# Attention heads with fewer gathered rows between them, later slots for the gate jobs, and softmax shares applied by a product with a diagonal

**Profiler page.** One profiled execution on the slowest core, in us unless ns is written; L12 is line 12 of the kernel. 1 busy time (PEld: TensorE's weight loads), 2 busy tenths in 40 slices (PEclk: granted clock), 3 DMA queues, 4 the chain that ended last, 5 costly groups with the idle time before them and its releaser, 6 DMA issues.

```text
span 3639.4 us, 38736 instructions
## 1 busy us (share of the span) xinstructions
PE 3386.8 (93%) x12726; PEld 2089.9 (57%) x12726; DVE 2616.5 (72%) x6009; ACT 858.6 (24%) x2206; POOL 1688.6 (46%) x1361
## 2 busy tenths in 40 slices
PE   6897889999899999999988969899997999999998
PEld 2454456889788444444435444478886964444443
DVE  0378887898976866666545798689988767656666
ACT  1214311147642000000021160111676310000000
POOL 2035465444632555566300653554455226556661
PEclk9897999999999999999989989999998999999999
DMA  8967688999999999999874865899999999999994
GB/s 342 339 218 278 203 321 317 379 371 369 408 389 381 392 414 413 399 414 413 350 264 160 334 216 205 309 386 378 358 382 408 381 369 409 414 413 396 412 414 169
DMA packets 413479, 1263.52 MB, mean 347 GB/s; under 512 B 35216, under 2 KB 139152, under 8 KB 370272
## 3 DMA queue, kind: packets, MB, share of 16 engines
q0 software_dynamic: 192000, 721.61, 51.2%
q1 hardware_dynamic: 171296, 514.20, 37.0%
q10 hardware_dynamic: 49984, 25.23, 2.3%
HBM read 1174.07 MB, written 86.84 MB: 346 GB/s over the span
## 4 chain that ended last, share of the span: by engine, by line
PE 64%; DVE 14%; DMA 11%; POOL 4%; issue 3%; ACT 2%; SPq 1%; ACTq 0%; DVEq 0%; POOLq 0%
PE P L1006 23%; PE P L978 12%; PE V L1006 6%; PE O L1006 6%; POOL ring L689 4%; PE P L775 4%; DVE late L1368 4%; DMA gate_d<-hT 3%; PE T L990 3%; PE P L952 3%; PE P L758 2%; DMA ring<-in_w_mod_dram 2%; DVE ring L1350 2%; DMA ring<-in_peer_u_dram,eidx 2%; DMA acts_d<-late 1%
## 5 line engine op out<-in xcount | busy, mean ns | idle before, releaser
L689 POOL DMA_INDIRECT ring<-in_peer_u_dram,eidx x768 | 985.4, 1283 | 1002.5 <-DVE ring L1350 639.4
L1350 DVE SCALAR_TENSOR_TENSOR ring<-ring,h 128x1024 f32<-128x1024 f32 x768 | 917.3, 1222 | 157.8 <-DMA ring<-in_peer_u_dram,eidx 153.2
L689 POOL DMA_INDIRECT ring<-in_peer_v_dram,eidx x512 | 663.7, 1296 | 646.3 <-DVE late L1368 391.0
L978 PE MATMUL P<-hT,w_ring 128*128 128x256 f32 x4096 | 922.4, 384 | 0.0
L1006 PE MATMUL P<-w_ring,area 128*128 128x512 f32 x2048 | 920.0, 592 | 1.8 <-issue 1.5
L978 PEld LDWEIGHTS P<-hT,w_ring 128*128 128x128 f32 x4096 | 778.9, 193 | 103.0
L1006 PEld LDWEIGHTS P<-w_ring,area 128*128 128x128 f32 x2048 | 388.7, 190 | 492.2 <-issue 492.2
L1368 DVE SCALAR_TENSOR_TENSOR late<-ring,dots,late 128x1024 f32<-128x1024 f32 x254 | 327.2, 1288 | 44.2 <-DMA ring<-in_peer_v_dram,eidx 30.0
L1368 DVE SCALAR_TENSOR_TENSOR h<-ring,dots,h 128x1024 f32<-128x1024 f32 x254 | 325.6, 1282 | 17.5 <-DMA ring<-in_peer_v_dram,eidx 1.7
L1006 PE MATMUL V<-w_ring,qT 128*128 128x512 f32 x512 | 261.4, 592 | 0.0
L1006 PE MATMUL O<-w_ring,qT 128*128 128x512 f32 x512 | 261.4, 592 | 0.0
(11 more groups left out here) (234 smaller groups left out, 3265.8 us busy)
## 6 DMA issues: line engine op xcount, KB each, us to landing
w_ring<-in_peer_uT_dram SPq DMA_DIRECT2D x128, 1024.0 KB, 8.6
w_ring<-in_peer_vB_dram SPq DMA_DIRECT2D x128, 1024.0 KB, 8.1
ring<-in_w_mod_dram POOLq DMA_DIRECT2D x48, 1024.0 KB, 8.5
w_ring<-in_peer_wq_dram SPq DMA_DIRECT2D x64, 512.0 KB, 6.3
h<-acts_d SPq DMA_DIRECT2D x64, 512.0 KB, 10.1
w_ring<-in_w_in_dram SPq DMA_DIRECT2D x48, 512.0 KB, 4.9
area<-gate_d SPq DMA_DIRECT2D x16, 1536.0 KB, 14.6
hT<-gate_d SPq DMA_DIRECT2D x16, 1536.0 KB, 14.8
```

The costliest lines, as they stand in the source:

```text
L689: pool.indirect_dma_start(out=ring[:, b, :], out_offset=None, in_=tables["uv".index(phase)], in_offset=bass.IndirectOffsetOnAxis(ap=eidx[: ...
L978: mm = pe.matmul(out[:, 0:TOKENS], w[:, c * P:(c + 1) * P], hT[:, c, TOKENS:2 * TOKENS], start=c == 0, stop=c == DC - 1)
L1350: dve.scalar_tensor_tensor(ring[:, b, :], ring[:, b, :], 1.0, h2[:, k, :], ALU.mult, ALU.mult, accum_out=dots[:, k, row:row + 1]).then_inc ...
```

**Timings so far.**

| | before |
|---|---|
| median of 3 executions | 3628.84 us |
| lowest to highest | 3628.4 to 3639.44 us |
| the profiled execution's own time | 3641.2 us |
| its span in the trace | 3639.4 us |
| PE busy | 3386.8 us (93%) |
| DVE busy | 2616.5 us (72%) |
| ACT busy | 858.6 us (24%) |
| POOL busy | 1688.6 us (46%) |

**Reference program.**

```python
def sink_probs(logits, sink):
    s = broadcast(sink, logits.shape[:-1] + (1,))
    p = softmax(concatenate([s, logits], axis=-1), axis=-1)
    return p[..., 1:]

def latent_attention(q, k, v, k_ctx, v_ctx, sink):        # 8 query heads, 2 key heads, 4 tiles
    ...
    p = sink_probs(concatenate([lb, lc], axis=-1), sink)  # up to 512 keys for a tile
    return pb @ vb + pc @ v_ctx

def peer(h, w_q, key1, key2, u_tab, v_tab):
    ...                                                   # top 16 of 256 pairs for 8 heads
    a = einsum('thkd,td->thk', u_tab[ib], xb)             # 128 slots for a token
    w = gelu(a) * gb
    return einsum('thk,thkd->td', w, v_tab[ib])

for l in range(2):
    mixing sub-layer, post-norm, peer sub-layer, post-norm
```

**Patch.**

- In the latent attention loop one gathered row follows the heads at places 0, 1, 2, 3, 4 and 7 of a tile, where ten rows stood in a tile before. The rows taken out stand elsewhere: 40 in place of 36 ahead of attention, 10 in place of 8 behind it, 6 in place of 4 at each of five key columns in the queries.
- VectorE adds the sink and takes the reciprocal for two heads at once, in every second step.
- ScalarE no longer multiplies the exponentials (up to 512 columns) by the reciprocal. It multiplies the 128 x 128 identity by it, into one of four buffers, and TensorE's transpose of the exponentials becomes a product with that diagonal matrix. ScalarE does two diagonals in one step and two copies from PSUM in the next.
- The slots of tiles 3, 4 and 1 are taken after blocks 48, 79 and 102 in place of 43, 75 and 101, and the gate chunks are spread over blocks from there.
- The gate jobs go round four PSUM banks in place of two, and each accumulator of the last sweep is waited for right before its first product.
- ScalarE's gelu of the prompt tile's dots stands behind query column 9 in place of ahead of 7, and three exponentials of the search stand at later blocks.

```diff
--- before.py
+++ after.py
@@ -59,9 +59,13 @@
 OH_AHEAD = OH_BUFS - 1
 ACT_SIDE = QUAD - 1
 PV_EARLY = 72
-IN_ROWS = 36
+IN_ROWS = 40
+HEAD_ROWS = (0, 1, 2, 3, 4, 7)
+BEFORE_OUT = 10
+COLUMN_ROWS = 6
 OUT_ROWS = 2
 QUERY_ROWS = 52
+PROMPT_GELU = 9
 PV_LATE = 100
 V_DONE = KEYS - 1
 
@@ -107,7 +111,7 @@
 
 
 
-SLOT_BLOCKS = {43: 3, 75: 4, 101: 1}
+SLOT_BLOCKS = {48: 3, 79: 4, 102: 1}
 
 SEARCH_CHUNKS = 22
 
@@ -117,8 +121,8 @@
 def chunk_block(k, q):
 
     if k == 3:
-        return 47 + q if q < SEARCH_CHUNKS else 70 + (q - SEARCH_CHUNKS) // 2
-    first, blocks = {4: (77, 23), 1: (103, 16)}[k]
+        return 52 + q if q < SEARCH_CHUNKS else 74 + (q - SEARCH_CHUNKS) // 2
+    first, blocks = {4: (81, 21), 1: (104, 16)}[k]
     return first + blocks * q // CHUNKS
 
 
@@ -154,6 +158,7 @@
 
 PLACED = [[stage_of(part)[0] for part in range(SUBS)].count(place) for place in range(3)]
 ACC = ["P0", "P1", "P2", "P3", "O", "V"]
+GATE_BANKS = ["T0", "V", "T1", "O"]
 ROWS = [("u", 0, 0, SLOTS), ("v", 0, 0, PV_EARLY), ("u", 1, 0, SLOTS), ("v", 0, PV_EARLY, PV_LATE),
         ("v", 0, PV_LATE, SLOTS), ("u", 2, 0, SLOTS),
         ("v", 2, 0, SLOTS)]
@@ -251,7 +256,7 @@
             if n == 0:
                 jobs += modulation("turned")
     for job in u_order():
-        jobs.append((job, {"u": f"P{job[1] % 4}", "slT": "O", "g": f"T{job[-1] % 2}"}[job[0]]))
+        jobs.append((job, {"u": f"P{job[1] % 4}", "slT": "O", "g": GATE_BANKS[job[-1] % len(GATE_BANKS)]}[job[0]]))
     jobs += [(("acc", t, half), ACC[2 * t + half]) for t in range(len(V_DENSE)) for half in range(2)]
     return jobs
 
@@ -376,6 +381,8 @@
         cand = probs[:, 0, :].rearrange("p (h n) -> p h n", h=PH)
         work = sb("work", [P, D])
         exps = [probs[:, 0, :], probs[:, 1, :], work[:, 0:512], work[:, 512:1024]]
+        diags = [best[:, 0:PH, :].rearrange("p h j -> p (h j)"), best[:, PH:2 * PH, :].rearrange("p h j -> p (h j)"),
+                 ixf[:, 0:PH, :].rearrange("p h j -> p (h j)"), ixf[:, PH:2 * PH, :].rearrange("p h j -> p (h j)")]
         apart = work[:, :].rearrange("p (h i j) -> p h i j", h=4, i=TOPK)
         acc = {0: late[:, 1024:2048], 2: h2[:, 1, :]}
         top = sb("top", [P, PH, TOPK])
@@ -856,7 +863,8 @@
                         out = begin(job)
                         pe.wait_ge(share_ready, l * (TILES * HEADS) + (GROUPS[g][t] * HEADS + h + 1))
                         for i in range(len(blocks(t)) if g == "S" else 1):
-                            mm = pe.transpose(out[:, i * P:(i + 1) * P], exps[h % 4][:, i * P:(i + 1) * P], ident[:])
+                            mm = pe.matmul(out[:, i * P:(i + 1) * P], exps[h % 4][:, i * P:(i + 1) * P], diags[h % 4],
+                                           start=True, stop=True)
                         finish(mm, job)
                         if n % 2:
                             for ahead in heads[n + AHEAD:n + AHEAD + 2]:
@@ -992,9 +1000,6 @@
                     finish(mm, job)
 
 
-                for t in range(len(V_DENSE)):
-                    for half in range(2):
-                        begin(("acc", t, half))
                 for b, t in dense_tail():
                     if t == 0:
                         pe.wait_ge(block_full[b // 2 % (WR // 2)], 16 * (l * (KEYS * 2 // WR) + KEYS // WR + b // WR + 1))
@@ -1003,6 +1008,8 @@
                         pe.wait_ge(wdot_ready, l * KEYS + b + 1)
                     w = wexp_T[:, b % 4, t * P:(t + 1) * P] if t < len(U_DENSE) else wdot_T[:, b % 4, :]
                     for half in range(2):
+                        if b == 0:
+                            begin(("acc", t, half))
                         mm = pe.matmul(bank[ACC[2 * t + half]][:, :], w, uv_ring[:, b // 2 % (WR // 2), b % 2, half * 512:(half + 1) * 512],
                                        start=b == 0, stop=b == KEYS - 1)
                         if b == KEYS - 1:
@@ -1080,14 +1087,11 @@
                             act.activation(exps[h % 4][:, 0:hi_col - lo_col], exps[h % 4][:, 0:hi_col - lo_col], ACT.Exp,
                                            scale=-1.0, bias=negmax[:, k % 2, h:h + 1], accum_out=rsum[:, k % 2, h:h + 1]
                                            ).then_inc(probs_done, 1)
-                        if 0 < n <= len(heads):
-                            t, h = heads[n - 1]
+                        for t, h in heads[n - 2:n] if n and n % 2 == 0 else []:
                             lo_col, hi_col = mask_cols(g, t)
-                            act.wait_ge(den_ready, l * (TILES * HEADS) + (GROUPS[g][t] * HEADS + h + 1))
-                            act.activation(exps[h % 4][:, 0:hi_col - lo_col], exps[h % 4][:, 0:hi_col - lo_col], ACT.Copy,
-                                           scale=den[:, h:h + 1]).then_inc(share_ready, 1)
-                        if n > 1:
-                            t, h = heads[n - 2]
+                            act.wait_ge(den_ready, (l * (TILES * HEADS) + GROUPS[g][t] * HEADS + h) // 2 + 1)
+                            act.activation(diags[h % 4], ident[:], ACT.Copy, scale=den[:, h:h + 1]).then_inc(share_ready, 1)
+                        for t, h in heads[n - 3:n - 1] if n > 1 and n % 2 else []:
                             lo_col, hi_col = mask_cols(g, t)
                             job = ("pT", g, t, h)
                             kv, col = divmod(head_at(h), HEADS // KV)
@@ -1146,8 +1150,6 @@
                                            ready(job)[:, :].rearrange("p (c n) -> p c n", c=4), ACT.Copy
                                            ).then_inc(emptied[BANK[job]], 1)
                     for j in range(2 * PH + 1):
-                        if g == "S" and j == 7:
-                            gelu_dots(0)
                         if j < 2 * PH:
 
                             job = ("query", g, j)
@@ -1165,6 +1167,8 @@
                                            ACT.Copy).then_inc(emptied[BANK[job]], 1)
                             if j == 4:
                                 modulation("turned")
+                        if g == "S" and j == PROMPT_GELU:
+                            gelu_dots(0)
 
                 def scaled_hots(k, q):
 
@@ -1188,11 +1192,11 @@
                                         16 * (l * (BATCHES // ACT_BUFS) + b // 2 // ACT_BUFS))
                         act.activation(act_st[b // 2 % ACT_BUFS][:, b % 2, :], ready(job)[:, 0:TOKENS], ACT.Gelu_apprx_tanh
                                        ).then_inc(emptied[BANK[job]], 1)
-                        if b == 18:
+                        if b == 24:
                             top_softmax(1)
-                        if b == 41:
+                        if b == 46:
                             top_softmax(3)
-                        if b == 65:
+                        if b == 70:
                             top_softmax(4)
                         if b == 100:
                             gelu_dots(1)
@@ -1636,10 +1640,11 @@
                     def shares(t, h):
                         k = GROUPS[g][t]
                         n = l * (TILES * HEADS) + (k * HEADS + h + 1)
+                        pair = slice(h - 1, h + 1)
                         dve.wait_ge(sink_exp, n)
                         dve.wait_ge(probs_done, n)
-                        link(dve.tensor_tensor(den[:, h:h + 1], esink[:, h:h + 1], rsum[:, k % 2, h:h + 1], ALU.add))
-                        dve.reciprocal(den[:, h:h + 1], den[:, h:h + 1]).then_inc(den_ready, 1)
+                        link(dve.tensor_tensor(den[:, pair], esink[:, pair], rsum[:, k % 2, pair], ALU.add))
+                        dve.reciprocal(den[:, pair], den[:, pair]).then_inc(den_ready, 1)
 
                     if g == "P":
                         link(dve.tensor_scalar(sink[:], sink[:], -1.0, None, ALU.mult))
@@ -1654,7 +1659,7 @@
                                                            mask[:, lo_col:hi_col],
                                                            -HD ** -0.5, sink[:, head_at(h):head_at(h) + 1], ALU.add, ALU.min,
                                                            negmax[:, k % 2, h:h + 1]), job)
-                        if n:
+                        if n and n % 2 == 0:
                             shares(*heads[n - 1])
                         if n < len(heads):
                             if n == 2:
@@ -1670,8 +1675,8 @@
                                                        out[:, :].rearrange("p (s d) -> p s d", d=HD),
                                                        bsT[:].unsqueeze(2).to_broadcast([P, SGG, HD]), ALU.add))
                                 empty(dve.tensor_tensor(su[:, t, :], su[:, t, :], tmp[:], ALU.mult), job)
-                            if g == "S":
-                                prompt_rows(2 if h in (2, 5) else 1)
+                            if g == "S" and h in HEAD_ROWS:
+                                prompt_rows(1)
 
                 def residual(g, n, t):
 
@@ -1711,7 +1716,7 @@
```

(6 more changed lines are left out.)

**After the run.** The edit hardly moved the run time (+0.3%).

The changed kernel takes 3644.41 us (median of 16 executions, 3635.74 to 3649.75) where the kernel before takes 3635.23 us (median of 16). The ratio is 1.003 with a 95% interval of 1.0019 to 1.0041: slower by 0.3%, 9 us between the medians. (One execution of the kernel before took 12390.76 us; it is in that median and not in the ratio.) The forecast was 3601 us and faster.

What follows compares the result with a forecast made beforehand. VectorE was taken to pace latent attention, busy 125.06 of 145 us. Heads 8 us, banks 6 us and slots 2 us made 16 us per layer, less 2 us for query rows: 28 us, 3629 to 3601 us, range 3568 to 3634.

Steps and rivals of the forecast that it cites:

- eight microseconds gained in the heads of each layer: Latent attention: a pair of heads would cycle in 6 to 6.5 us against 6.5 us now, gaining 8 us per layer.
- VectorE's relief: Latent attention: 16 fewer gathered rows save 20 us, paired shares about 5 us, returned rows cost 5 us: 20 us net per layer.
- The rival in the prediction: Latent heads: pair cycle costs 0.9 us more per pair, 15 us per layer, eating the gates' gain: about 3645 us; slower 0.11.
- The product costs what the transpose does: Latent heads, TensorE: the product with the diagonal should cost what the transpose does, a float32 matmul of 0.35 us.
- The rows ahead of attention: Before latent attention: four rows come back there and delay the first head, estimated at 5 us.
- Four banks and later slots: Gates: four banks save say 6 us of TensorE's 14.2 us wait, later slots 2 us of a 4.2 us wait.
- The queries: Query stage: the rows moved there cost some 2 us per layer.

**Why the prediction was wrong.**

**The main cause.** The change puts the softmax steps of the latent heads into pairs, and this order costs 29 us: with it alone undone, the changed kernel takes 3615.46 us instead of 3644.41 us (ratios to the kernel before 0.9948 and 1.003). The order and not the product with the diagonal is what costs: in pairs the kernel takes 3644.41 us with the product and 3644.02 us with the scaling and the transposes put back, and head by head 3615.46 us with the product and 3616.20 us without. VectorE was given less to do in attention (100 us busy instead of 125 us in the same window), but the time turned into a new wait. TensorE takes the scores of heads n+3 and n+4 behind the products of head n, where n is odd. Head by head, the products of head n-1 are done while ScalarE still works on head n. In pairs, both heads' diagonals come late and together, so both heads' products stand ahead of the next scores, and the mask, the exponential and the next diagonals wait behind them. VectorE's wait for scores went from 5.7 us in the kernel before to 30.1 us in the changed one, and is 5.6 us with the order undone (second layer: 4.9, 27.6 and 6.8 us). The TensorE clock does not explain it: with 36 rows ahead of attention and the same mean granted clock, 0.87, the heads took 103.3 us in pairs and 90.1 us head by head. The waits:

```profile
DVE work L1658 <- PE P L818: 24.8, 7, 5.3
DVE probs L1658 <- PE P L818: 5.3, 3, 3.0
```

```profile
DVE work L1658 <- PE P L818: 5.3, 6, 1.2
...
DVE probs L1658 <- PE P L818: 0.3, 1, 0.3
```

The first fence is the changed kernel, the second the one with the order undone, both from the first to the last mask of the first layer (waiter, what it waited for: total us, times, longest).

**The second cause.** Four gathered rows more ahead of attention cost 12 us: with 36 instead of 40 the changed kernel takes 3632.12 us (ratio 1.0, 0.9984 to 1.0017, instead of 1.003, 1.0019 to 1.0041). TensorE had finished the input projection 5.1 us before the first mask, and idled. In the runs with the order undone these rows cost 14 us (3615.46 us with 40 rows, 3601.62 us with 36). Undoing both gives 3601.62 us, so the changed kernel holds a gain of 34 us (3601.62 us beside 3635.22 us of the kernel before on the same chip, ratio 0.991) and spends it, and some 9 us more, on these two. In the traces that gain is 25.5 us of attention (96.4 and 95.4 us instead of 109.7 and 107.6 us) and 15.7 us of output projection and queries, over the two layers.

**The step that failed: eight microseconds gained in the heads of each layer.** The prediction added the pieces of the new order to a cycle of 6 to 6.5 us for a pair of heads, set it against 6.5 us now, and so counted up to 0.5 us gained for each of 16 pairs. Measured from first to last mask, the heads went from 101.8 to 106.8 us in the first layer and from 100.8 to 104.5 us in the second: 6.4 and 6.3 us for a pair before, 6.7 and 6.5 us after. The new cycle was sized about right, in part by luck: the products of a pair were counted at 2.8 us and took 2.0 us at the full clock and 3.6 us in a stretch at half clock. What was wrong is that it gains on the old one, and that it was taken as what the lighter heads leave: the order head by head has its own cycle, shorter by one head's products, and the prediction had not added it up. With the order undone the heads take 88.3 and 90.6 us, 5.5 and 5.7 us for a pair. So the lighter heads and the diagonal are worth 13.5 and 10.2 us in the two layers, and the pairs take back 18.5 and 13.9 us.

**A term that fell out of the sum.** The four rows more ahead of attention were priced at 5 us, as a delay of the first head, and taken off VectorE's relief (20 and 5 less 5 us). Then the 8 us of the cycle took the place of that relief, and the delay went with it. It comes on top of the cycle, so by the prediction's own numbers attention would have gained 3 us per layer and not 8 us.

**The rival in the prediction** was the pair cycle too, at 0.9 us more for a pair and 15 us more for a layer, with the gelu holding ScalarE longer in the queries, about 3645 us. The kernel takes 3644.41 us. The mechanism is there, and the agreement of the time is luck. A pair took 0.3 and 0.2 us more than before, which is 5.0 and 3.7 us for a layer. The rest of the 9.7 and 12.1 us that attention lost is the later first mask: it stood 0.2 us behind the end of the input projection and 1.7 us ahead of it in the two layers, and now stands 5.1 and 6.1 us behind. The gates' gain of 8 us for a layer, which this sum set against the loss, did not come, and the queries won instead of losing. Slower had been given a chance of 0.11, far too little for a cycle whose estimate lay within its own error of the present pace.

**The product costs what the transpose does.** Wrong as a size, and harmless in these runs. The prediction read the 0.35 us of a transpose's record as the price of a float32 matmul of a block. 4 blocks take 1.13 us as float32 products and 0.63 us as transposes, at the full clock, because a product of a block has two records and a transpose one. Put into the kernel before by itself, the product did not slow it (3626.32 us, ratio 0.9983). In the first layer's heads TensorE waited 24.3 us for ScalarE instead of 33.6 us, and the mean granted clock was 0.86 instead of 0.76. The clock was higher with the product in the other two comparisons as well: 0.83 beside 0.77 in pairs, 0.87 beside 0.73 head by head. The Trainium skill, in "TensorE: Matmul & The Clock Gate", Part 4: PE-mode transpose, says that a transpose does not count as busy for the clock in the way a product does; the rise of the granted clock in these runs agrees, though the same change also made TensorE's stretches of work longer and no run here parts the two. The Trainium skill's "Perfetto Trace Analysis", section Transposes, advises transposes in place of standard matmuls. By the records that is right here (0.63 us against 1.13 us), by the time of the kernel it gains nothing.

**The rows ahead of attention** were sized at 5 us a layer. In the time of the kernel they cost 12 us, 6 us a layer, so the price was about right; it was left out of the sum, as said above. The first mask started 5 us later against the projection than in the kernel before, and the heads behind it took 3.5 us longer than with 36 rows in the first layer (106.8 us against 103.3 us) and 2.9 us in the second (104.5 us against 101.6 us). The mean granted clock from first to last mask is 0.83 with 40 rows and 0.87 with 36, and TensorE's longest wait for the first diagonals is 13.8 us and 7.3 us. That the idle time costs clock is read from the traces and was not parted by a run.

**Four banks and later slots** were sized at 8 us for a layer. The `u` sweep went from 566.9 to 568.1 us and from 571.4 to 570.0 us: nothing. TensorE's waits in that stretch were 26.6 us before and 29.2 us after, in the first layer. The ones for the emptying of a gate bank left (14.2 us before), and waits for one-hot matrices and slots of ScalarE came (7.1, 5.7 and 4.9 us). By these waits more banks for the output did not help where ScalarE, which empties them, also makes the inputs. That is a reading of the traces: no run here undid the banks or the slots alone.

**The queries** were to lose 2 us for a layer, and output projection and queries together won 7 to 8 us. In every run with the rows at their new places they take 190 to 192 us, and with the product alone in the kernel before 199 to 200 us. TensorE's waits for ScalarE's query copies there went from 9.9 us to 3.4 us, which fits the gelu that now stands two columns later: ScalarE waited 6.6 us for the last gathered row ahead of it in the first layer, and now does not wait. This too is read from the traces alone.

**What to carry to other kernels.**

When an engine is relieved in a loop over several engines, work out the loop's cycle in both the old and the new order, piece by piece, before counting the relief: the longest chain from one score to the next is what is left. Batching two steps to save small instructions (5 us of VectorE for a layer here) puts both items' work on that chain, and cost 29 us. Work moved ahead of a stage is free only if it ends before the stage's other inputs are there.

**What the hardware showed that I had not expected.**

A float32 product of 128 x 128 with the identity or a diagonal has two records and takes 1.8 times as long as the transpose of the same block (1.13 us against 0.63 us for four blocks). In a stage where TensorE waits much of the time, this extra work cost nothing: with the product put into the kernel before by itself, TensorE was busy 7.5 us longer in the first layer's heads, at 0.86 instead of 0.76 of the full clock, and they were 2 us shorter; in the second layer they were 0.5 us longer (101.3 us against 100.8 us). Part of the extra work went into TensorE's waits, 24.3 us instead of 33.6 us, and part was paid by the clock, as its other products there took 28.9 us instead of 34.7 us (scores and products with v). The clock has two levels, so these means say how long it was at the lower one in the first layer's heads, as an estimate: in the kernel before (1 - 0.76) / 0.5 = 48% of 101.8 us, 49 us, and with the product alone 28% of 99.8 us, 28 us.
